# The norms of a two-layer hybrid backbone, done in two parts of the tokens

### Which function is being tuned?

```python
for l in range(2):
    hx = rmsnorm(x) * (1 + sc1) + sh1            # norm n1
    y_x = token_mixers(hx @ w_in[l])             # retention, Fourier, short convolution
    x = x + g1 * (y_x @ w_out[l])                # "out"
    h2 = rmsnorm(x) * (1 + sc2) + sh2            # norm n2
    x = x + g2 * conv_ffn(h2, w_up[l], w_conv[l], w_down[l])   # "up", "down"
    # the context stream goes through the same weights in layer 0
return rmsnorm(x, final_norm_g)                  # norm "final"
```

### What does the change do?

For the four norms the columns are divided into two parts: latent and context (512 and 256) where both streams run, else the two halves of the latent tokens (256 and 256). The last two slabs ahead of such a norm run the first part of both, then the second part of both; the first part's sums and roots are placed among the second part's products, and its scaling follows. The next two slabs run their first part behind the first part's chain and their second part behind the second part's. Weights of these slabs stay in their buffers until the second part has used them. Cut to its core:

```diff
+NORMS = ["n2_0", "n1_1", "n2_1", "final"]
+def norm_parts(name):
+    return [(0, 0, T), (1, T, TC)] if name in NORMS[:2] else [(0, 0, C), (0, C, T)]
...
-            for k in range(KB):
-                sp.wait_ge(out_ready, k + 1)
-                sp.dma_start(io["out"][k, :, :], fin[:, k, :]).then_inc(out_stored, 16)
-            sp.wait_ge(out_stored, 16 * KB)
+            for part, (_, a, b) in enumerate(norm_parts("final")):
+                for k in range(KB):
+                    sp.wait_ge(out_ready, KB * part + k + 1)
+                    sp.dma_start(io["out"][k, :, a:b], fin[:, k, a:b]).then_inc(out_stored, 16)
+            sp.wait_ge(out_stored, 16 * 2 * KB)
...
+                for k in range(KB - 2):
+                    x_ready(k)
+                    if k == 0:
+                        nc.scalar.activation(root_probe[:, :], eps[:, :], ACT.Sqrt)
+                    square(k, 0, ncol)
+                for k in (KB - 2, KB - 1):
+                    act.wait_ge(part_added, at_ + k - (KB - 3))
+                    square(k, 0, mid)
+                act.wait_ge(*drained_by(first + KB - 2))
+                square(KB - 2, mid, ncol)
+                root(0)
+                if sh is not None:
+                    high(0, 0)
+                    high(0, 1)
+                act.wait_ge(*drained_by(first + KB - 1))
+                square(KB - 1, mid, ncol)
+                if sh is None:
+                    root(1)
+                    return
+                high(0, 2)
+                high(0, 3)
+                root(1)
+                for part in range(2):
+                    for k in range(4 * (1 - part), KB):
+                        high(part, k)
...
+                def update(k, part, ins_sem):
+                    st, a, b = parts[part]
+                    nc.vector.scalar_tensor_tensor(x[:, k, a:b], pair[k % 2][:, a:b], mod(lx, st, kind, k), x[:, k, a:b],
+                                                   ALU.mult, ALU.add).then_inc(ins_sem, 1)
...
+                def scale(part, k):
+                    st, a, b = parts[part]
+                    if k == 0:
+                        dve.wait_ge(s["rbc_ready"], part + 1)
+                    if k > 1:
+                        dve.wait_ge(s["h_ready"], KB * part + k - 1)
+                    nc.vector.scalar_tensor_tensor(nt[k % 2][:, a:b], aux(2 + part)[:, 0:b - a], mod(l, st, sc, k),
+                                                   x[:, k, a:b], ALU.mult, ALU.mult).then_inc(s["nt_ready"], 1)
+                def low(part, k):
+                    st, a, b = parts[part]
+                    dve.wait_ge(s["hi_ready"], KB * part + k + 1)
+                    nc.vector.scalar_tensor_tensor(h_lo[:, k, a:b], nt[k % 2][:, a:b], mod(l, st, sh, k),
+                                                   h_hi[:, k, a:b].bitcast(fp32), ALU.add, ALU.subtract)\
+                        .then_inc(s["h_ready"], 1)
...
+                for k in (KB - 2, KB - 1):
+                    if mods is not None:
+                        dve.wait_ge(mod_loaded[k % 2], 16 * ((mods + k) // 2 + 1))
+                        mod_dots(mod_slot[k % 2][:, :], MOD_START + mods + k, k % 2, mod_used)
+                    if k == KB - 2:
+                        add_square(name, ncol, (k - 1) % 2, k - 1)
+                    dve.wait_ge(part_done, at_ + k - (KB - 3))
+                    update(k, 0, part_added)
+                add_part(KB - 2, 0, KB - 1)
+                if mods_in is not None:
+                    mods_in()
+                dve.wait_ge(done, first + KB - 1)
+                update(KB - 2, 1, drained[0])
+                add_part(KB - 2, 1, KB + 1)
+                invert(0)
+                if sc is None:
+                    finish(0, 0)
+                else:
+                    scale(0, 0)
+                    scale(0, 1)
+                    low(0, 0)
+                dve.wait_ge(done, first + KB)
+                update(KB - 1, 1, drained[1])
+                if sc is None:
+                    for k in range(1, 5):
+                        finish(0, k)
+                    invert(1)
+                    for k in range(5, KB):
+                        finish(0, k)
+                    for k in range(KB):
+                        finish(1, k)
+                    return
+                for k in range(1, KB):
+                    if k + 1 < KB:
+                        scale(0, k + 1)
+                    low(0, k)
+                    if k == 3:
+                        invert(1)
+                scale(1, 0)
+                for k in range(KB):
+                    if k + 1 < KB:
+                        scale(1, k + 1)
+                    low(1, k)
...
-                    with dve.Fori(1 if name else 0, KB // 2) as i:
+                    with dve.Fori(1 if name else 0, pairs) as i:
                         two_blocks(i)
-                    steps[0] = start + per * (KB // 2)
+                    steps[0] = start + per * pairs
...
+            def part_tile(p, s, n, order, hi, lo, name, part, ready):
+                k = order[n]
+                _, a, b = norm_parts(name)[part]
+                opens = n == 0 and (part == 0 or a == T)
+                if part == 0 and n == 4:
+                    pe.wait_ge(split, 4 * s + 4)
+                hi_ready, lo_ready = ready(part, n) if ready is not None else (None, None)
+                if hi_ready is not None:
+                    pe.wait_ge(*hi_ready)
+                w = slice(n * P, n * P + P)
+                for j, (wt, xt) in enumerate(((w_hi, hi), (w_lo, hi), (w_hi, lo))):
+                    if j == 2 and lo_ready is not None:
+                        pe.wait_ge(*lo_ready)
+                    ins = nc.tensor.matmul(pair[p][:, a:b], wt[p][:, w], xt[:, k, a:b], start=opens and j == 0,
+                                           stop=n == len(order) - 1 and j == 2, skip_group_check=True)
+                if part == 1:
+                    if n == 3:
+                        ins.then_inc(half_done[p], 1)
+                    elif n == len(order) - 1:
+                        ins.then_inc(done, 1)
+                return ins
...
-                ncol = cols[-1][1]
                 rest = (order, hi, lo, cols, ready)
-                first_pair(first, *rest, last_late(len(order), 2 if ncol > T else 4))
-                slabs(first + 2, KB // 2 - 1, *rest)
-                for w in free:
-                    pe.wait_ge(*w)
-                sum_squares(name, ncol)
-                spread_roots(name, ncol)
+                first_pair(first, *rest, last_late(len(order), 2 if name in NORMS[:2] else 4))
+                slabs(first + 2, KB // 2 - 2, *rest)
+                s0, at_ = first + KB - 2, 2 * NORMS.index(name)
+                one = (order, hi, lo, name)
+                for p in range(2):
+                    begin(p, s0 + p, pair_uses(s0))
+                    for n in range(len(order)):
+                        ins = part_tile(p, s0 + p, n, *one, 0, None)
+                    ins.then_inc(part_done, 1)
+                for p in range(2):
+                    pe.wait_ge(part_added, at_ + p + 1)
+                    for n in range(len(order)):
+                        if p and n == 4:
+                            part_roots(name, 0)
+                        part_tile(p, s0 + p, n, *one, 1, None)
+                    if p == 0:
+                        for w in free:
+                            pe.wait_ge(*w)
+                        part_sums(name, 0)
+                if name == "final":
+                    part_sums(name, 1)
+                    part_roots(name, 1)
+            def pair_behind_norm(first, name):
+                s, uses = norms[name], pair_uses(first)
+                one = (all_k, h_hi, h_lo, name)
+                def ready(part, n):
+                    return (s["hi_ready"], KB * part + n + 1), (s["h_ready"], KB * part + n + 1)
+                for part, lag in ((0, 3), (1, 1)):
+                    for p, k in in_turns(KB, lag):
+                        if part == 0 and k == 0:
+                            begin(p, first + p, uses)
+                        part_tile(p, first + p, k, *one, part, ready)
+                        if part == 0 and (p, k) == (0, 2):
+                            part_sums(name, 1)
+                        if part == 0 and (p, k) == (0, 5):
+                            part_roots(name, 1)
...
-                        first_pair(up, all_k, h_hi, h_lo, cols, parts_ready(n2["hi_ready"], n2["h_ready"], len(cols)),
-                                   in_turns(KB, 3))
+                        pair_behind_norm(up, f"n2_{l}")
```

More of the change, by code:

```diff
@@ L251, in build_program @@
     done = sem("slab_done")
+    part_done, part_added = sem("first_part_done"), sem("first_part_added")
     half_done = [sem(f"half_slab_done{i}") for i in range(2)]
@@ L467, in norm, with norm_in_parts, square, root @@
```

(106 more changed lines are left out.)

### Where does the old version spend its time?

How to read it: one execution, slowest core, us unless ns; L and a number is a source line. 1 busy time by engine, 2 the same in 40 slices (tenths; PEclk the granted TensorE clock), 3 DMA queues, 4 the chain that set the end, 5 groups by cost and what they waited for, 6 DMA issues and landing times.

```text
span 1668.1 us, 24031 instructions
## 1 busy us (share of the span) xinstructions
PE 1600.2 (96%) x8780; PEld 1328.9 (80%) x8780; DVE 905.4 (54%) x1310; ACT 326.7 (20%) x489; POOL 893.1 (54%) x846
## 2 busy tenths in 40 slices
PE   8999899989899999999999998998999999999997
PEld 2778788878788888888888887877877788888886
DVE  2697544376778865784277626635543542242343
ACT  2512111231321200221022214121231320120221
POOL 1156333385355465554455442554466677777774
PEclk9999999999899999999999998999999999999999
DMA  8245111243143343332334222331223232323322
GB/s 347 91 162 170 45 41 50 73 152 106 60 141 109 119 158 101 126 126 76 99 117 131 82 76 70 107 92 61 64 76 101 76 99 90 101 97 105 101 88 101
DMA packets 49644, 174.52 MB, mean 105 GB/s; under 512 B 6449, under 2 KB 6833, under 8 KB 48561
## 3 DMA queue, kind: packets, MB, share of 16 engines
q1 hardware_dynamic: 45504, 167.79, 30.1%
q10 hardware_dynamic: 4080, 5.94, 1.3%
HBM read 167.41 MB, written 2.10 MB: 102 GB/s over the span
## 4 chain that ended last, share of the span: by engine, by line
PE 72%; DVE 17%; issue 5%; ACT 2%; POOL 1%; DMA 1%; DVEq 1%; ACTq 1%; SPq 0%; POOLq 0%
PE pair L1020 63%; DVE aux L631 3%; DVE tg L962 2%; PE pair L1073 2%; DVE tv L962 2%; DVE h_lo L736 1%; DVE nt L720 1%; DVE hid_lo L990 1%; PE aux L1232 1%; DVE tv L987 1%; POOL w_lo L401 1%; ACT hid_hi L609 1%; PE aux L1202 1%; PE aux L1290 1%; ACT tv L601 1%
## 5 line engine op out<-in xcount | busy, mean ns | idle before, releaser
L399 POOL TENSOR_SCALAR w_hi<-raw 128x512 fp32r<-128x512 f32 (+1 forms) x420 | 298.7, 711 | 719.0 <-PE pair L1020 628.9
L401 POOL TENSOR_TENSOR w_lo<-raw,w_hi 128x512 fp32r<-128x512 f32 (+1 forms) x420 | 596.0, 1419 | 35.1
L1020 PE MATMUL pair<-h_hi,w_hi 128*128 128x512 f32 x1888 | 572.3, 361 | 11.6 <-POOL w_lo L401 7.2
L1020 PE MATMUL pair<-h_lo,w_hi 128*128 128x512 f32 x1888 | 567.0, 358 | 11.1 <-DVE h_lo L736 9.3
L1020 PE MATMUL pair<-h_hi,w_lo 128*128 128x512 f32 x1888 | 563.0, 356 | 0.0
L1020 PEld LDWEIGHTS pair<-h_lo,w_hi 128*128 128x128 f32 x1888 | 310.4, 190 | 73.2 <-DVE h_lo L736 18.4
L1020 PEld LDWEIGHTS pair<-h_hi,w_hi 128*128 128x128 f32 x1888 | 311.7, 191 | 69.1 <-issue 12.0
L1020 PEld LDWEIGHTS pair<-h_hi,w_lo 128*128 128x128 f32 x1888 | 311.0, 190 | 51.7
L631 DVE CUSTOM_DVE_ANT_0 aux<-mod_slot,c_b 128x1024 f32<-128x1024 f32 x160 | 227.3, 1420 | 7.1 <-DMA mod_slot<-in_mods 4.0
L926 DVE SCALAR_TENSOR_TENSOR x<-pair,modv,x 128x256 f32 (+3 forms) x96 | 60.6, 659 | 217.5 <-PE pair L1020 217.4
L1020 PE MATMUL pair<-hid_hi,w_hi 128*128 128x512 f32 (+1 forms) x528 | 161.2, 360 | 5.0 <-ACT hid_hi L609 5.0
(11 more groups left out here) (136 smaller groups left out, 1006.0 us busy)
## 6 DMA issues: line engine op xcount, KB each, us to landing
raw<-in_slabs SPq DMA_DIRECT2D x210, 512.0 KB, 3.4
mod_slot<-in_mods SPq DMA_DIRECT2D x80, 512.0 KB, 3.5
start_slot<-in_start_mods SPq DMA_DIRECT2D x8, 1024.0 KB, 13.5
x<-in_x SPq DMA_DIRECT2D x4, 768.0 KB, 18.1
rot<-kT ACTq DMA_DIRECT2D x32, 64.0 KB, 2.1
rot<-Y ACTq DMA_DIRECT2D x32, 64.0 KB, 2.2
out<-fin SPq DMA_DIRECT2D x8, 256.0 KB, 2.1
c_b<-in_c SPq DMA_DIRECT2D x1, 512.0 KB, 4.0
```

Source lines behind the costliest of these rows:

```text
L399: nc.gpsimd.tensor_scalar(w_hi[p][:, a:b], raw[p][:, a:b], 1.0, 1.0, ALU.mult, ALU.mult).then_inc(split, 1)
L401: nc.gpsimd.tensor_tensor(w_lo[p][:, a:b], raw[p][:, a:b], w_hi[p][:, a:b].bitcast(fp32), ALU.subtract).then_inc(split, 1)
L1020: ins = nc.tensor.matmul(out[:, a:b], wt, xt[:, a:b], start=first and k == 0, stop=last and k == 2)
```

### What were the times without the change?

| | us |
|---|---|
| median of 3 runs (lowest to highest) | 1658.15 (1657.6 to 1663.88) |
| the profiled execution, its time / span | 1669.98 / 1668.1 |
| TensorE busy, share of the span | 1600.2, 96% |
| VectorE / ScalarE / GpSimd busy | 905.4 / 326.7 / 893.1 |
| mean granted TensorE clock (of 2.4 GHz) | 0.978 |
| 62 products of 512 columns, from 1640 on, at clock 1.00 | 14.00 |
| window 429 to 434 (n2 of layer 0): TensorE clock | 0.50 |
| window 1290 to 1296 (n2 of layer 1): TensorE clock | 0.62 |

### Faster or slower?

New time over old: 0.9955, so close to no change.

The changed kernel took 1655.26 us (median of 8 runs, 1652.3 to 1658.7), the kernel before 1662.58 us beside it: a ratio of 0.9955, 95% interval 0.994 to 0.9971. It is faster, by about 7 us where 24 were forecast, and above the range of 1621 to 1647 us.

The account below looks back on a forecast made before the run. TensorE was taken to bound the kernel nearly everywhere, waiting at the four norms for their chain. Gains of 10 + 10 + 5 + 1 - 2 = 24 us gave 1634 us, range 1621 to 1647.

Parts of the forecast that it names:

- What bounds it: Whole kernel: TensorE bounds it nearly everywhere; at the four norms it waits for the chain of squares, root, scaling and splitting.
- VectorE still sets the pace: Behind the norms: 768 columns cost VectorE 2 x 1.14 us a block, 18 us for eight, about what the products need.
- The pair's products: TensorE's work in the pair behind a wide norm, put at 16.9 us, against VectorE's 18 us for eight blocks.
- The change adds nothing to the chain.: At the norms: no added chain work; the first part starts one part earlier, under 48 products of 256 columns, 5.7 us.
- 2 us given back: Later release of weights moves GpSimd's splitting under the chain, where it can slow VectorE: 2 us lost in all.
- The end of the next pair about 10 us earlier: Pair behind a norm: ends about 10 us earlier in each of two wide norms, 5 us in n2 of layer 1.
- The final norm: Last norm of the kernel: gains about 1 us, as its tail keeps root, last half and store.
- The rival that would have made it slower: Three norms: GpSimd's splits stretch VectorE's chains, late weights starve following pairs, some 8 us each, giving 1660 us; slower 0.02.

### Why was the prediction right on the sign and wrong on the size?

Below, a *stretch* is the time from the first product of the last pair ahead of a norm to the first product behind the pair that follows the norm, and the *chain* runs from VectorE's first scaled block to the end of its last low part.

The main cause: done in two parts, VectorE's chain of a norm starts earlier but is longer, and in n2 of layer 1 it grew by more than its head start. There the first block was scaled 4.8 us earlier (11.6 us behind the beginning of the last pair instead of 16.4), but the chain took 19.3 us instead of 12.5, so its last low part, for which the last products of the next pair wait, came 2.0 us later (30.9 instead of 28.9), and the norm lost 2.0 us where 5 were forecast as a gain. These are 7 of the 11 us by which the stages, read from the traces (13 us), stayed behind the forecast (24). With n2 of layer 1 alone put back to the whole width, its stretch fell from 34.3 to 31.8 us and the kernel took 1649.2 us instead of 1655.3 (ratios to the kernel before of 0.9900 and 0.9955). In n2 of layer 0 the chain started 6.4 us earlier and took 21.5 us instead of 19.0, in n1 of layer 1 6.0 us earlier and 21.2 instead of 19.0: these two gained 5.7 and 7.7 us, 10 each forecast.

- *What bounds it.* That TensorE waits at the norms for this chain, and that a head start under the other part's products shortens the wait, was right: in both wide norms the next pair ended 8.6 us earlier, against a forecast of 10. That VectorE still sets the pace there did not hold to the end of the pair: behind the first blocks TensorE's products followed one another without an idle time of 0.15 us, and with the chain 1.0 us shorter (GpSimd's low parts cut to 16 columns) the pair of n2 of layer 0 ended where it had, 40.7 us behind the beginning of the last pair. The pair's products, put at 16.9 us, are 16.5 by the prediction's own paces, 48 x (0.226 + 0.118).
- *"The change adds nothing to the chain."* This is the step that failed. In n2 of layer 1 the halved width is the largest term: two instructions on a block of 512 columns take 1.45 us from one block to the next, and on 256 columns 0.91 us (timelines of VectorE in n2 of layer 1, first the kernel before, then the changed one):

```profile
1293.35 0.75 DVE L720 SCALAR_TENSOR_TENSOR nt<-aux,modv,x 128x512 f32<-128x512 f32 x1
...
1294.80 0.75 DVE L720 SCALAR_TENSOR_TENSOR nt<-aux,modv,x 128x512 f32<-128x512 f32 x1
```

```profile
1279.25 0.48 DVE L832 SCALAR_TENSOR_TENSOR nt<-aux,modv,x 128x256 f32<-128x256 f32 x1
...
1280.16 0.48 DVE L832 SCALAR_TENSOR_TENSOR nt<-aux,modv,x 128x256 f32<-128x256 f32 x1
```

Two halves cost 1.82 us, 0.37 us more, which is 3.0 us for eight blocks. The prediction charged TensorE for its halved products (0.5 us a pair) and VectorE nothing. The Trainium skill, "VectorE: DVE Perf Modes", section "The TRN2 errata — SBUF-src ops pay a fixed extra latency per instruction", says that many small tiles pay a fixed cost each; these lines agree.

The rest of the 6.8 us in this norm is mostly GpSimd's splitting (the next point) and idle time of VectorE: 1.55 us before it inverts the second part's root and 0.35 us before it scales the second part, since the second part's sums and spreading stand among the first part's products on TensorE, which had waited and then ran at half clock. In the two wide norms VectorE's instructions were 512 and 256 columns wide before too, so no width was halved. There a block takes 1.45 + 0.91 us in two turns and took 2.23 us in one, 1.0 us for eight; the other 1.2 to 1.5 us are terms of under 0.5 us each, such as the update of x that now lies inside the chain (0.4 us).

- *"2 us given back" to GpSimd's splitting.* The mechanism was right and the size was not. The weights of these pairs are held until their second part, so their splitting runs under the chain. In n2 of layer 1 it held up VectorE's low parts (1.08, 1.39 and 0.99 us instead of 0.48), TensorE waited 0.55 and 1.49 us, and its clock then stood at half for 6.8 us with products at hand. With those GpSimd instructions cut to 16 columns the waits became shorter, the clock stayed at 1.00, the chain took 16.2 us (still 3.7 longer than over the whole width), and the stretch fell by 3.4 us, to 30.9: in this norm alone more than the 2 us that were put down for all. In n2 of layer 0 the same cut changed nothing in the stretch (43.85 and 43.87 us), as TensorE did not wait for the end of the chain.
- *"The end of the next pair about 10 us earlier" as the gain.* This is the second step that failed: that end was not what the following pair waited for. Both slabs now end together, just behind the chain's last block, and the following pair waits until VectorE has read PSUM buffer 0: 3.15 us in n2 of layer 0. So of 8.6 us the stretch kept 5.3. Behind the wait one slab took 1.6 us longer at half clock, but by the eighth hidden block the gain was 5.5 us, so that loss was made up. In n1 of layer 1 ScalarE alone empties the buffer, the wait is 0.2 us, and 8.2 us of 8.6 were kept. With VectorE's reads of that first block cut to 16 columns the wait was 1.37 us, the half clock was gone, and the kernel was 3.8 us faster. Running slab 0's second part whole ahead of slab 1's left the stretches of the two n2 norms at 43.5 and 34.3 us and lengthened that of n1 of layer 1 from 38.9 to 40.5: in that order the products wait for the chain's last low parts, so the order alone gives nothing.
- *The final norm*, 1 us: the stage gained 1.5 us.
- *The rival that would have made it slower*, splits that hold up VectorE's chain and weights that come late, some 8 us at each of three norms: the first half came true in one norm of three, which lost 2.0 us. In the trace of the changed kernel TensorE does not wait for split weights within 40 us of the start of any of the three chains.

One thing stays open. The stages gained 13 us in the traces, the medians 7.3 and 8.9 us. The start of the program, which the change does not touch, took 335.7 to 343.4 us in eight traces, more than that difference; whether it is longer on average in the changed kernel (the traces show no sign of it: 336.5 and 343.0 us before, 335.7 to 343.4 in the six others), or its executions with a trace were favourable, these runs do not tell. The three kernels run without the changed one beside them (n2 of layer 1 whole, the other order, the low parts cut) lie by their ratios 3.5 to 6.5 us further below it than their stretches account for, which stays open as well; the account above rests on the stretches.

### What carries over to other kernels?

Cutting a chain in two to hide its start repeats the fixed cost of each instruction that it makes narrower: price the engine that runs the chain at the narrower width before the engine that waits for it, and compare where the chain's last block ends, not where its first begins, and whether the consumer still waits for that block. Then ask what the consumer behind the gain waits for next: here the drain of the buffer that was filled last, the reads that must end before it can be filled again. A norm whose pair is drained by an engine that is free (n1 of layer 1) kept 8.2 of 8.6 us; the one whose instructions were halved in width lost.

### What did the runs show of the hardware?

- VectorE's instruction with two SBUF inputs (h_lo from nt and h_hi) took 1.08 and 1.39 us where GpSimd's w_lo ran and ended 0.28 us behind it; the update of x, with one SBUF input, took 0.47 us while GpSimd made a high part (1272.48 to 1273.27). The Trainium skill, "SBUF — State Buffer", section "Who interferes with whom", says that a VectorE instruction with two SBUF inputs contends with a GpSimd instruction that reads SBUF; the trace agrees, and so does the run with w_lo cut short (0.48 us).
- Half clock cost time here where products were at hand. In n2 of layer 1 both kernels show some 6.8 us of it; in 2 us of it the kernel before issued 2 matmuls, since it was waiting, and the changed one 10, where 19 fit at full clock.
